# A two-layer attention and expert trunk: the last expert's rows by a one-hot product, norms on VectorE, and the meta tokens' attention inside the value projection

**Profiler page.** One profiled execution on the slowest core, in us unless ns is written; L12 is line 12 of the kernel. 1 busy time (PEld: TensorE's weight loads), 2 busy tenths in 40 slices (PEclk: granted clock), 3 DMA queues, 4 the chain that ended last, 5 costly groups with the idle time before them and its releaser, 6 DMA issues. The chain is left out here.

```text
span 1020.4 us, 13503 instructions
## 1 busy us (share of the span) xinstructions
PE 826.3 (81%) x4664; PEld 702.4 (69%) x4664; DVE 639.9 (63%) x1166; ACT 522.7 (51%) x795; POOL 187.1 (18%) x167
## 2 busy tenths in 40 slices
PE   5997799989739999992199999899887399999900
PEld 5997678777627877772188899678776378777700
DVE  5424676654856988893941554337557489888737
ACT  5222355444416888883421764226224188888622
POOL 1400002102221222220540000001223112223115
PEclk9999599889959999997599999889988599999965
DMA  9921100011365999998611622214225479999562
GB/s 281 256 92 42 42 2 23 2 42 43 124 189 180 367 358 364 370 365 271 214 42 46 207 83 84 95 60 160 78 83 177 166 247 380 368 375 352 201 228 82
DMA packets 75517, 182.12 MB, mean 178 GB/s; under 512 B 11584, under 2 KB 31248, under 8 KB 75456
## 3 DMA queue, kind: packets, MB, share of 16 engines
q1 hardware_dynamic: 55136, 128.01, 36.5%
q0 software_dynamic: 13824, 32.04, 8.7%
q10 hardware_dynamic: 6496, 21.30, 5.6%
HBM read 170.42 MB, written 27.39 MB: 194 GB/s over the span
## 5 line engine op out<-in xcount | busy, mean ns | idle before, releaser
L1906 PE MATMUL bank<-w_hi,xT_hi 128*128 128x512 f32 (+1 forms) x712 | 288.6, 405 | 8.3 <-DVE xT_lo L1605 4.7
L1908 PE MATMUL bank<-w_lo,xT_hi 128*128 128x512 f32 (+1 forms) x712 | 278.3, 391 | 0.0
L1907 PE MATMUL bank<-w_hi,xT_lo 128*128 128x512 f32 (+1 forms) x712 | 277.7, 390 | 0.0
L1485 DVE TENSOR_TENSOR w_lo<-w_raw,w_hi 128x1024 fp32r<-128x1024 f32 x182 | 216.5, 1221 | 9.3 <-ACT w_hi L983 8.9
L983 ACT ACTIVATE w_hi<-w_raw 128x1024 fp32r<-128x1024 f32 x182 | 189.4, 1060 | 25.9 <-DMA w_raw<-in_moe_w_gate_dram 14.0
L1906 PEld LDWEIGHTS bank<-w_hi,xT_hi 128*128 128x128 f32 x712 | 138.1, 194 | 35.7 <-DVE xT_lo L1605 5.5
L1908 PEld LDWEIGHTS bank<-w_lo,xT_hi 128*128 128x128 f32 x712 | 136.6, 192 | 28.9
L1907 PEld LDWEIGHTS bank<-w_hi,xT_lo 128*128 128x128 f32 x712 | 137.5, 193 | 24.6
L1258 DVE TENSOR_TENSOR w_lo<-w_raw,w_hi 128x1024 fp32r<-128x1024 f32 x64 | 81.4, 1317 | 85.6 <-ACT w_hi L879 85.6
L1906 PE MATMUL bank<-xT_hi,w_hi 128*128 128x264 f32 x304 | 87.5, 288 | 3.2 <-DVE xT_lo L1264 2.5
L1908 PE MATMUL bank<-xT_lo,w_hi 128*128 128x264 f32 x304 | 87.2, 287 | 0.0
(11 more groups left out here) (261 smaller groups left out, 1148.4 us busy)
## 6 DMA issues: line engine op xcount, KB each, us to landing
w_raw<-in_moe_w_gate_dram SPq DMA_DIRECT2D x64, 512.0 KB, 9.9
w_raw<-in_moe_w_up_dram SPq DMA_DIRECT2D x64, 512.0 KB, 10.2
w_raw<-in_moe_w_down_dram SPq DMA_DIRECT2D x64, 512.0 KB, 9.0
w_raw<-in_gla_w_in_dram SPq DMA_DIRECT2D x24, 512.0 KB, 8.0
arena<-y_d ACTq DMA_DIRECT2D x16, 512.0 KB, 7.4
w_raw<-in_attn_w_in_dram SPq DMA_DIRECT2D x12, 512.0 KB, 7.8
h_d<-zrow ACTq DMA_DIRECT2D x10, 512.0 KB, 2.7
w_raw<-in_attn_w_out_dram SPq DMA_DIRECT2D x8, 512.0 KB, 11.4
```

Source lines behind the costliest of these rows:

```text
L1485: nc.vector.tensor_tensor(split_unit(w_lo, u), raw_unit(u), split_unit(w_hi, u).bitcast(F32), ALU.subtract).then_inc(lo_done, 1)
L1906: nc.tensor.matmul(acc, a_hi, b_hi, start=first, stop=False)
L1907: nc.tensor.matmul(acc, a_lo, b_hi, start=False, stop=False)
L1908: return nc.tensor.matmul(acc, a_hi, b_lo, start=False, stop=last)
```

**Old kernel.**

- median of 3 runs: 1027.0 us (1024.92 to 1027.73)
- profiled execution, its own time: 1022.52 us
- its span: 1020.4 us
- busy in the span: PE, DVE, ACT, POOL: 81%, 63%, 51%, 18%
- mean granted TensorE clock: 0.886

**Computes.**

```python
for i in range(DEPTH):
    mix = sliding_sink_attention(h, ...) if i % 2 == 0 else gla_mixer(h, ...)
    h = layer_norm(ALPHA * h + mix, ln_g[i, 0], ln_b[i, 0])
    ffn = hier_moe(h, ...)     # sum over the two chosen experts of weight * (silu(h Wg) * (h Wu)) Wd
    h = layer_norm(ALPHA * h + ffn, ln_g[i, 1], ln_b[i, 1])
return h[:, N_META:]
```

**Patch.**

- Attention: the value projection of a tile is issued between the scores of the first steps, with its own banks of PSUM; the copies of side keys and values move with it.
- The last expert's result is not scattered. Its 128 rows stay on the chip, split in high and low parts, and a 0/1 matrix (token number equals the row's own) multiplies them, so that each row of a tile gets its result in PSUM; VectorE adds it with the weight that the row gives to this expert. A scatter of zeros, early in the layer, writes the places in y_d.
- The loads of y for four tiles are issued on SyncE once the scatters of 15 experts have landed, in the first layer ahead of the weights from unit U_GL on. Residual tiles are loaded and scaled by ScalarE before the experts.
- Gain and bias of these norms are applied by VectorE in two fused passes; centring on ScalarE and gain and bias on GpSimd go.
- In the projections behind the first layer the next tile's transposes stand in the middle of a tile's second projection.

```diff
@@ gpsimd, experts
-                load_z(0)
-                load_z(1)
+                for n in range(TILES):
+                    load_z(n)
...
+                    if b == 2:
+                        nc.gpsimd.iota(token_no, [[1, (TILES + 1) * P]], base=1, channel_multiplier=0,
+                                       allow_small_or_imprecise_dtypes=True).then_inc(pool_set, 1)
+                        nc.gpsimd.memset(zeros, 0.0).then_inc(pool_set, 1)
+                        pool.wait_ge(pool_set, 3 * l + 3)
+                        pool.indirect_dma_start(y_d[l], bass.IndirectOffsetOnAxis(
+                            ap=idx[:, 1, NE - 1:NE].bitcast(U32), axis=0), zeros, None, bounds_check=2 * L - 1,
+                            oob_is_err=False).then_inc(last_zero, 16)
+                    if b == NE - 1:
+                        break
...
-                for n, t in enumerate(moe_tiles(l)[:-1]):
-                    affine(z_rows(n)[:rows(t)], rows(t), norms_before[l] + n + 1).then_inc(h2_ready[l], 1)
@@ sync
+            def load_early(l):
+
+                all_stored(sp, l)
+                sp.wait_ge(xt_full, NE * (l + 1))
+                for n in range(EARLY):
+                    if n == 1:
+                        sp.wait_ge(ht_full, NE * (l + 1))
+                    load_y(sp, l, n)
...
                 for u in range(U_GV, U_MOE1):
+                    if u == U_GL:
+                        load_early(0)
                     load_unit(u)
             load_moe(1)
+            load_early(1)
@@ scalar
+                for n in range(TILES):
+                    scale_z(n)
                 x_high(0)
...
-                y_evac(NE - 1)
+                act.wait_ge(dn_used, 2 * NE * (l + 1))
+                nc.scalar.activation(xT_hi[:, :, L - META:L - META + P], ps_x[1][:, :, :], ACT.Copy).then_inc(last_hi, 1)
@@ vector, experts
+                    if b == NE - 1:
+                        dve.wait_ge(pool_set, 3 * l + 3)
+                        nc.vector.tensor_scalar(last_of, token_no.rearrange("p (t n) -> p t n", n=P),
+                                                rt_q[:, 0:3, :].rearrange("p t e -> p (t e)")[:, 3 * NE - 2:3 * NE - 1],
+                                                None, ALU.is_equal).then_inc(last_rows, 1)
...
+                all_stored(dve, l)
+                stored_rows(0)
                 for n in range(NT):
                     R = rows(T[n])
                     z, st = z_rows(n)[:R], comb_st[:R, n % 2, :]
-                    y0, y1 = (y_rows(n, k)[:R] for k in range(2))
-                    dve.wait_ge(weighed, len(order) * l + n + 1)
-                    mark(nc.vector.scalar_tensor_tensor(out=y0, in0=y1, scalar=wgt[:R, n, 1:2], in1=y0, op0=ALU.mult, op1=ALU.add))
-                    settle()
-                    nc.vector.scalar_tensor_tensor(out=z, in0=z, scalar=ALPHA, in1=y0, op0=ALU.mult,
-                                                   op1=ALU.add).then_inc(comb_used, 1)
+                    dve.wait_ge(last_full, len(order) * l + n + 1)
+                    nc.vector.scalar_tensor_tensor(out=z, in0=ps_last[n % 2][:R], scalar=last_w[:R, n:n + 1], in1=z,
+                                                   op0=ALU.mult, op1=ALU.add).then_inc(comb_used, 1)
                     dve.wait_ge(comb_used, len(order) * l + n + 1)
                     moments(z, st)
...
+                    refine(st[:, 13:14], st[:, 14:15], st[:, 15:16])
+                    mark(nc.vector.scalar_tensor_tensor(out=z, in0=z, scalar=st[:, 12:13], in1=gb[:R, 0, :],
+                                                        op0=ALU.subtract, op1=ALU.mult))
+                    settle()
+                    nc.vector.scalar_tensor_tensor(out=z, in0=z, scalar=st[:, 14:15], in1=gb[:R, 1, :], op0=ALU.mult,
+                                                   op1=ALU.add).then_inc(h2_ready[l], 1)
+                    if n + 1 < NT:
+                        stored_rows(n + 1)
+                    if l == 0:
+                        low(n)
@@ tensor, attention
-            pe.wait_ge(side_done, 1)
+            pe.wait_ge(lo_done, U_V + 2)
+            v_project(0)
+            pe.wait_ge(q_out, 10)
             scores(0)
+            v_project(1)
             scores(1)
+            v_project(2)
             pe.wait_ge(prm[1], 16 * 7)
             for n in range(NS):
                 i, t, g = steps[n]
                 if n + 2 < NS:
+                    if n + 2 == NKV:
+                        pe.wait_ge(side_done, 1)
                     scores(n + 2)
+                if n < 2:
+                    v_project(n + 3)
                 p_transpose(n)
@@ tensor, last expert
+            def last_expert(l, n):
...
+                for i, xT in enumerate((xT_hi, xT_lo)):
...
+                    for h in range(2):
+                        last = nc.tensor.matmul(ps_last[n % 2][:rows(t), 512 * h:512 * h + 512],
+                                                last_of[:, t, 0:rows(t)],
+                                                xT[:, 4 * h:4 * h + 4, L - META:L - META + P], start=(i == 0),
+                                                stop=(i == 1))
+                last.then_inc(last_full, 1)
...
+            h2_turn(0)
+            for n, t in enumerate(moe_tiles(0)):
+                if n + 2 <= TILES:
+                    last_expert(0, n + 2)
+                pe.wait_ge(h2_lo, n + 1)
+                g_project(2 * n + 1, t, U_GV)
+                g_project(2 * n + 2, t, U_GV + 4, n + 1 if n < TILES else None)
```

More of the change, by code:

```diff
@@ L200, in build_trunk @@
         ps_r = bank[:, 5, :]
+        ps_v = [bank[:, 6 + b, 0:256] for b in range(2)]
         ps_y = bank[:, 6:8, :]
@@ L206, in build_trunk @@
         ps_rank = bank[:, 4, 0:(TILES + 2) * NE].rearrange("p (t e) -> p t e", e=NE)
+        ps_last = [bank[:, 4 * b:4 * b + 2, :].rearrange("p b n -> p (b n)") for b in range(2)]
         ps_tab = bank[:, 4, 256:256 + 3 * NE].rearrange("p (e c) -> p e c", c=3)
@@ L280, in build_trunk @@
         x_landed = [sem(f"x_landed{i}") for i in range(TILES + 1)]
-        z_again = [sem(f"z_again{i}") for i in range(2)]
+        z_landed = [sem(f"z_landed{i}") for i in range(2)]
         cst = sem("cst")
@@ L394, in build_trunk @@
         um_full = sem("um_full")
-        h3_stored = [sem(f"h3_stored{i}") for i in range(2)]
+        h_stored_before = [16 * ((len(order) + 1 - b) // 2) for b in range(2)]
+        z_landed_before = [16 * ((len(order) - 1 - b) // 2) for b in range(2)]
         lg_full = sem("lg_full")
@@ L425, in B2, with stored_count, all_stored @@
             return b // 2 + 2 * turn[0]
-        Y_COUNT = 16 + 16 * NE // 2
+        EARLY = TILES
+        last_of = xT_hi[:, KF:KF + TILES + 1, 3 * P:4 * P]
+        def stored_count(b, l):
+            return 16 * (1 + (NE - b) // 2) * (l + 1)
+        def all_stored(eng, l):
+            for b in range(2):
+                eng.wait_ge(y_stored[b], stored_count(b, l))
+            eng.wait_ge(last_zero, 16 * (l + 1))
         def moe_steps(eng, step):
@@ L453, in load_y, with seen, rounds_of, further @@
                 eng.dma_start(y_rows(n, k)[:rows(t)], y_d[l][k * L + t * P:k * L + t * P + rows(t), :]
[L454 to L462, removed]
-            eng.wait_ge(idx_ready[l], 1)
[L465 to L478, removed]
+                              ).then_inc(done or comb_y[n % TILES], 16)
+        def seen(l, n):
+            return n // TILES + (2 * l if n % TILES == 0 else l)
+        def rounds_of(eng, l):
+            eng.wait_ge(idx_ready[l], 1)
+            return eng.value_load(rounds[0:1, 0:1], min_val=0, max_val=ROUNDS - 1)
+        def further(eng, l, n, body, unroll=False, stored=False, start=None, first=None, last=None):
+            def one(r):
+                if start:
+                    start(r)
+                if unroll:
+                    for e in range(NE):
+                        body(r, e)
+                else:
+                    with eng.Fori(0, NE) as e:
+                        body(r, e)
+                    if stored:
+                        eng.wait_ge(ov_s[l], 16 * NE * r)
+            with eng.If(n >= 1):
+                if first:
+                    first()
+                one(1)
+                for r in range(2, ROUNDS):
+                    with eng.If(n >= r):
+                        one(r)
+                if last:
+                    last()
         def moe_tiles(l):
@@ L654, in moe_pool, with early_in @@
                                             oob_is_err=False).then_inc(y_stored[b % 2], 16)
-                for b in range(2):
-                    pool.wait_ge(y_stored[b], Y_COUNT * (l + 1))
+                def early_in():
+                    all_stored(pool, l)
+                    for n in range(EARLY):
+                        pool.wait_ge(comb_y[n], 32 * (1 + seen(l, n)))
                 def more(r, e):
@@ L674, in more @@
                         pool.wait_ge(ov_s[l], 16 * q + 16)
```

(48 more changed lines are left out.)

228 lines of the change are left out of this document (128 added, 100 removed).

**Predicted.** It took three stretches as bound by a latency chain, TensorE's supply and VectorE. Gains of 11, 15 and 1.5 us, less 1.5 us for residual tiles, make 26 us: 1001 us, range 992 to 1011.

**Effect.** Faster: a run takes 2.7% less time than it did.

| | before | after |
|---|---|---|
| median | 1025.96 us (4 runs, 1024.82 to 1027.73) | 998.01 us (4 runs, 995.80 to 999.61) |
| ratio of the times | | 0.9726, 95% interval 0.9707 to 0.9746 |
| span of the profiled execution | 1020.4 us | 994.1 us |
| busy: PE, DVE, ACT, POOL | 81%, 63%, 51%, 18% | 84%, 67%, 52%, 15% |
| mean granted TensorE clock | 0.886 | 0.899 |

The account below looks back on a forecast made before the run.

Parts of the forecast that it names:

- the price inside the expert layers: Before each expert layer: four residual tiles are loaded and scaled, perhaps 1.5 us lost in all.
- Attention: 11 us forecast: Attention's start: the walk through 16 meta rows goes beside about 11 us of value projection; about 11 us gone.
- Transition: 18 us earlier, less 3 for added TensorE work, 15 us: End of the first expert layer: next projections start near 491, 18 us earlier; added TensorE work 3 us; net 15 us.
- the forecast's 4.91 us: End of the first expert layer: loads of y wait for the scatter before the last, issued 4.91 us earlier.
- The 3 us of added TensorE work: Inside TensorE's stretch after the first expert layer: three one-hot products and one set of transposes add 3 us.
- Tail: 1.5 us forecast: Last tail: combining starts about 978 instead of 985.23, VectorE takes 9.2 us a tile, ending near 1015; gain 1.5 us.
- The way to 1033 us: Expert layers: residual loads delay gathers, y loads starve projections, VectorE's norms limit; ends near 1033 us; slower: chance 0.03.

**Why the prediction was right.**

The forecast was 1001 us (992 to 1011), and the time is 998.0: 28 us saved where 26 were forecast. Three of the four terms of its sum have the right mechanism, one of them too small in size. The fourth, the price inside the expert layers, was a third of the true one and left out its main part. That the total came so close is in part luck: 3 us too little at the transition and 3 us too little in the price cancel.

- **The main cause of the outcome.** Two halves. With the attention's part alone the kernel took 1011.5 us, 14.3 less than before. The other 13.5 us come from the expert part, nearly all at the transition between the layers: from the end of the last expert's products to the first projection 20.9 us pass instead of 41.7. This shorter transition comes only in small part from the one-hot product: with the last expert scattered as before it was 23.1 us, so 18.6 of the 20.8 us are there without it, and the kernel as a whole was 6 to 7 us faster. What makes it are the loads of y that go ahead of weights (eight units put first cost 5 to 7 us), projections that start as soon as one tile is ready (a start 9.1 us later cost 6 to 8 us), and a norm that stays on VectorE (centring on ScalarE and gain and bias on GpSimd, put back into the changed kernel, cost 10 to 11 us, of which 4.3 at the start of the projections). Each piece was measured from the changed kernel alone. Together they give 20 to 26 us, more than the 13.5 that they share, so they overlap: all three move the same start.
- **Attention: 11 us forecast.** The walk through the 16 meta rows goes beside the value projection. Right: the first gather of the expert layer comes 11.4 us earlier in the trace (12.6 gained in the attention, 1.2 lost ahead of it). In the stretch from 94.0 to 107.7 us TensorE is busy 10.12 us instead of 3.13. The forecast that the clock would fall later also held, from 0.65 to 0.83 in this stretch; it still falls, to 0.60 between 101 and 112 us, where TensorE is busy 7.5 us of 11 and its longest waits are for VectorE. Among nine traces with this part the gather comes 9.6 to 14.0 us earlier than in the trace before, so the size is known no better than that.
- **Transition: 18 us earlier, less 3 for added TensorE work, 15 us.** Right in mechanism, too small in size: 20.8 us at its start. The forecast's pieces were 11 us for an earlier combination of the first tile, 4 for the norm on VectorE and 5 for not waiting for the second tile; they make 20, and it wrote 18. Measured behind the end of the products, the combination comes 13.0 us earlier, from the combination to the first transposes 9.4 us pass instead of 12.7, with one more pass in them, and from there to the first projection 4.4 instead of 8.9. The 13.0 are 9.0 us for loads of y that leave earlier (1.6 us behind the products instead of 10.6) and 4.0 us for loads that bring the first tile sooner (5.4 us instead of 9.5). The mis-sized piece is the forecast's 4.91 us for waiting on the scatter before the last. That scatter itself was also waited for less long, 5.0 us from its issue to the loads where the last one took 8.8 before, since the weights from the ninth unit on are now issued behind the loads (the DMA engines are busy 0.36 of that wait, and 0.93 from 468 to 476 us before). The forecast named this relief and gave it no number. With the last expert scattered as before the loads still leave 5.0 us earlier than in the kernel before, which is the relief alone. The 3 us of added TensorE work can't be told apart in the traces: the stretch behind is 3.2 us longer, but it was 3.3 us longer with the attention's part alone too.
- **Tail: 1.5 us forecast.** Right: 1.3 us. The loads leave 5.2 us earlier behind the products and their first tile is combined 1.4 us sooner behind them (5.9 instead of 7.3 us), but VectorE's tiles then follow each other 9.3 us apart instead of 7.3.
- **Price inside the expert layers: 1.5 us forecast for four residual tiles. This step failed.** The layers got 4.6 us longer. The forecast didn't price the scatter of zeros. Six traces of kernels with the zeros at the third expert have 341.9 to 347.2 us in the two layers together, 344.1 in the mean; with the zeros moved ahead of the weights' stream it was 339.9, and in the kernel with neither zeros nor the four early residual tiles 339.8. So the zeros cost about 4.2 us. The residual tiles, which the forecast did price, cost about 0.3 us: without zeros between the experts' stores, the two traces that have them show 339.9 and 340.3, and the two that don't 339.7 and 339.8.
- **The way to 1033 us that the forecast named.** It didn't come. The residual loads cost nothing that can be measured, and behind the first projection TensorE waits for no tile. But the norms do hold TensorE up, and take nearly all back, once the order of the instructions is less kind: with the next tile's transposes ahead of the current tile's projections, as before, the kernel took 1024.3 us. VectorE's speed alone wasn't the limit there, since with ScalarE's high part and square root put ahead of its copies of values as well it took 1003.9.
- **What the sum hid.** The forecast credited the one-hot product with the earlier loads and never set it against its own costs. With the last expert's rows scattered and all else kept, the kernel took 990.6 us (ratio 0.9667, against 0.9726 for the change). The product brings the first combination 3.6 us forward in the first layer and 2.8 in the second. It costs one VectorE pass of 1.28 us on each tile, 1.4 us ahead of the first projection and 5.3 us in the tail, so the two ends together lose 0.3 us; and the zeros cost about 4.2 us more. About 1.5 us of the 6 between the two spans lie in other stretches and are not explained.

**What to carry to other kernels.**

When a change bundles several things at one transition, price each against its own cost: here a trick that removed a transfer from the critical wait cost more in passes and traffic than the transfer, once the weights were kept out of its way. Traffic added to a stretch whose DMA engines are fully busy costs time, however idle the engine that issues it is (here about 2 us for 512 KB); put it where the queues are light. The order of instructions on ScalarE, VectorE and TensorE is one schedule: one small square root behind a copy that waits for a product turned a start that is 9 us later, worth 6 to 8 us, into a loss of 26 us (1024.3 us with it there, 1003.9 with it ahead). And a traced stretch of one execution is no finer than its spread: stretches of the same code differed by 2 to 4 us between traces here, so sum them or take several before one of 2 us is called a cause.

**What the runs showed of the hardware.**

A VectorE instruction on a single column took 2.00 us instead of 0.16 while GpSimd worked on a full tile. One such instruction of the kernel before, GpSimd and then VectorE in the transition:

```profile
498.29 2.36 POOL L604 TENSOR_TENSOR zrow<-zrow,gb 128x1024 f32<-128x1024 f32 x1
```

```profile
498.67 2.00 DVE L1379 TENSOR_TENSOR arena<-arena 128x1 f32<-128x1 f32 x1
```

After, the same instruction with GpSimd idle:

```profile
472.15 0.16 DVE L1442 TENSOR_TENSOR arena<-arena 128x1 f32<-128x1 f32 x1
```

VectorE's instruction ends at 500.67, within 0.02 us of GpSimd's pass. The Trainium skill, page "SBUF — State Buffer", section "Who interferes with whom", states that a VectorE instruction with two SBUF inputs contends with a GpSimd instruction that reads SBUF, and that contention for the port pair they share is an exclusive lock. The trace agrees: 500.67 against 500.65 us. So part of what norms on GpSimd cost was paid by VectorE, 1.84 us in this instance; in its busy time that counts as work.

From the issue of a scatter of 512 KB to the loads that wait for it 8.76 us passed beside weight loads from another queue, in the first layer of the kernel before (DMA share 0.93 from 468 to 476 us). In its second layer, where no weights follow, 4.78 us passed (973.18 to 977.96, DMA share 0.14):

```profile
973.18 0.98 POOL L651 DMA_INDIRECT y_d<-arena,idx  x1 [3.92 <-ACT arena L1001]
...
977.96 4.55 ACTq L453 DMA_DIRECT2D arena<-y_d  x8
```

With the weights held back and the last expert scattered it was 3.81 us in the first layer too, at a share of 0.23. The Trainium skill, page "DMA: Bandwidth & Descriptors", section "Issuing engines are not separate DMA queues", says that transfers started by different engines run on the same 16 DMA engines and interleave. The traces agree, 3.81 against 8.76 us for the same last scatter.

TensorE's granted clock is 0.50, the lower of its two levels (1.2 and 2.4 GHz), while the engine stands still between the layers (472 to 500 us in the kernel before, 463.3 to 475 us after). The first matmuls behind the stop can pay for it: in the kernel with the last expert scattered, where TensorE is idle for 18.76 us ahead of the first transposes, the first ten matmuls of the projections follow each other about 0.43 us apart and the next ones 0.23. In the changed kernel only the first one is slow.
